# Band attention scored in windows of 256 keys with halves of a neighbour block in the two row halves of the array, and a block one with the bias skewed through memory

## The edit

- The band pattern scores, for each tile of 128 queries, the 256 keys from 64 before it to 64 behind it (192 at the two ends), and transposes seven blocks of 128 keys, four of them aligned with a query tile's own keys. The value product of a block between two query tiles is made as two products of 64 rows, one in each row half of the array: one goes to a bank of its own and VectorE adds it to the output.
- The bias is written to memory once for each of 128 rows and read back skewed; the reversed identity and its products are gone.
- In block one, the split of the weights that follow the value projection is put at other places, the shares of each head pair are made ahead of the projection steps and not between them, and the banks of the memory's transposes are turned round.
- The exponential of level 1 moves from the gate step to the step of the last level.
- The residual is transposed unscaled ahead of the cross-attention's query projection; the norm's factor goes into the scale of the exponential and into its maximum.

```diff
+            elif out == "va":
+                self.early_free = free
+                splits = [self.split_of(u, free) for u in (self.coming[i:i + 1] if i < 2 else [])]
...
-BAND = [(i, k) for i in range(TT) for k in range(max(0, i - 1), min(TT, i + 2))]
+BAND = [(n // 2, (n + 1) // 2) for n in range(2 * TT - 1)]
 OWN = [(i, i) for i in range(TT)]
 
 SCORES = (3, 4, 5, 6, 7)
 
 SCORE_PLACES = [(0, 3, 0, 0), (1, 3, 2, 0), (0, 2, 1, 0), (1, 2, 3, 0), (0, 1, 4, 0), (1, 0, 3, 3 * P), (0, 0, 1, 3 * P), (1, 1, 4, 2 * P)]
 
-BAND_PLACES = [(1, 0, 0, True), (2, 1, 0, True), (0, 2, 0, False), (3, 2, 2 * P, True)]
+WINDOW = 2 * P
+BAND_PLACES = [(0, RADIUS, WINDOW - RADIUS), (1, 0, WINDOW), (2, 0, WINDOW), (3, 0, WINDOW - RADIUS)]
...
-    near_ready = filled_by(s.add("flip", SIDE))
...
+    def split_later(n):
+        s.add("split", splits=[s.split_of(s.coming[n], s.early_free)])
+
     scores(0)
     go(steps, 16)
     shares(0)
-    mem_ready = mem_turn(range(6), (0, 1, 2))
+    mem_ready = mem_turn(range(6), (1, 2, 0))
+    split_later(2)
     weights(0)
-    mem_ready += mem_turn(range(6, KC), (0,))
+    mem_ready += mem_turn(range(6, KC), (1,))
+    split_later(3)
     steps = chain(s.bank_steps("kx", "T", "memT", ready=mem_ready, blk=0, banks_at=(0, 1, 0, 1)),
                   s.bank_steps("kx", "T", "memT", blk=1, banks_at=(0, 1, 0, 1)),
                   s.bank_steps("vx", "tok", "memT", banks=2, blk=0), s.bank_steps("vx", "tok", "memT", banks=2, blk=1))
     for p in range(1, A_HEADS // 2):
         scores(p)
         heads(p - 1)
-        go(steps, 2 if p < 3 else 1)
         shares(p)
-        go(steps, 1)
+        go(steps, 3 if p < 3 else 2)
         weights(p)
         go(steps, 1)
     s.add("reload", ready=filled_by(turned_p[-1]))
...
-    tile_by_tile(s.bank_steps("add", "tok", "mid", dst="x", blk=1), lambda tt: scale("x", tt, "evac"))
-    act_ready = norm("norm_xattn", "act")
-
-    s.gemm("qx", "T", "act", ready=act_ready, blk=0)
+    s.gemm("add", "tok", "mid", dst="x", blk=1)
+    act_ready = norm("norm_xattn", "act", of=ready())
+
+    steps = s.bank_steps("qx", "T", "act", ready=act_ready, blk=0)
+    go(steps, 1)
+    x_rstd = s.add("rms_x", counts={"rstd": 1}).rstd
+    go(steps, 16)
     half_done = ready()
     steps = s.bank_steps("qx", "T", "act", blk=1)
     go(steps, 1)
-    s.add("ca_qk", (4, 5), {"smax": 1}, h=0, ready=half_done)
+    s.add("ca_qk", (4, 5), {"smax": 1, "nmax": 1}, h=0, ready=half_done, rstd=x_rstd)
...
-        qk_banks = lambda h: (4, 5, 6) if p == 0 else (4 + h % 2,)
-        t_banks = (4, 5, 6) if p == 0 else (6,)
+        qk_banks = lambda h: (4, 5) if p == 0 else (4 + h % 2,)
+        t_banks = (4, 5) if p == 0 else (6,)
...
-            s.add("bt_pv", (7,), h=h, p=p, ready=filled_by(t) + (v_ready if h == 0 else []))
+            s.add("bt_pv", (6, 7) if p == 0 else (7,), h=h, p=p, ready=filled_by(t) + (v_ready if h == 0 else []))
...
-                elif k == "flip":
-                    pe.wait_ge(mirror_in, 16)
-                    pe.wait_ge(near_in, 16)
-                    for n in range(4):
-                        begin(SIDE[n], st.fill[n], turn)
-                        pe.matmul(psum[:, SIDE[n], :], mirror[:], near_back[:, 2 * n:2 * n + 2, :].rearrange("q h j -> q (h j)"),
-                                  start=True, stop=True).then_inc(bank_done[SIDE[n]], 1)
...
+                        rows = y if st.of in (None, "opening") else x
+                        mm = pe.transpose(psum[:, n, tt * P:tt * P + P], rows[:, tt, c * P:c * P + P], ident[:])
...
-                        mm = pe.transpose(psum[:, b, n % 4 * P:n % 4 * P + P], src[:, n * P:n * P + P], ident[:])
+                        c0 = n * P + (RADIUS if st.p == 0 else 0)
+                        mm = pe.transpose(psum[:, b, n % 4 * P:n % 4 * P + P], src[:, c0:c0 + P], ident[:])
...
-                        for i, n, c0, ends in BAND_PLACES:
-                            b = st.banks[n]
-                            if c0 == 0:
-                                begin(b, st.fill[n], turn)
-                            ks = [kt for q_, kt in BAND if q_ == i]
-                            mm = pe.matmul(psum[:, b, c0:c0 + P * len(ks)], q_b[:, st.h, i * P:i * P + P],
-                                           k_b[:, st.h, ks[0] * P:(ks[-1] + 1) * P], start=True, stop=True)
-                            if ends:
+                        for i, lo, w in BAND_PLACES:
+                            b = st.banks[i // 2]
+                            if i % 2 == 0:
+                                begin(b, st.fill[i // 2], turn)
+                            c0, k0 = i % 2 * WINDOW + lo, i * P - RADIUS + lo
+                            mm = pe.matmul(psum[:, b, c0:c0 + w], q_b[:, st.h, i * P:i * P + P], k_b[:, st.h, k0:k0 + w],
+                                           start=True, stop=True)
+                            if i % 2 == 1:
...
-                    begin(7, st.fill[0], turn)
+                    for b, fill in zip(st.banks, st.fill):
+                        begin(b, fill, turn)
                     wait_ready(pe, st.ready, turn)
-                    blocks = blocks_of(st.p)
-                    for i in range(TT):
-                        ks = [kt for q_, kt in blocks if q_ == i]
-                        for kt in ks:
-                            n = blocks.index((i, kt))
-                            mm = pe.matmul(psum[:, 7, i * P:i * P + P], v_b[:, kt, st.h * P:st.h * P + P],
-                                           pt_b(st)[:, n * P:n * P + P], start=(kt == ks[0]), stop=(kt == ks[-1]))
-                    mm.then_inc(bank_done[7], 1)
+                    mine = slice(st.h * P, st.h * P + P)
+                    if st.p == 0:
+                        apart, summed = (psum[:, b, :] for b in st.banks)
+                        for i in range(TT):
+                            pe.matmul(summed[:, i * P:i * P + P], v_b[:, i, mine], pt_band[:, 2 * i * P:2 * i * P + P],
+                                      start=True, stop=(i == 0))
+                            if i > 0:
+                                both = pt_band[:, (2 * i - 1) * P:2 * i * P]
+                                later = pe.matmul(apart[:, (i - 1) * P:i * P], v_b[0:RADIUS, i, mine], both[0:RADIUS], start=True, stop=True)
+                                earlier = pe.matmul(summed[:, i * P:i * P + P], v_b[RADIUS:P, i - 1, mine], both[RADIUS:P],
+                                                    start=False, stop=True)
+                        later.then_inc(bank_done[st.banks[0]], 1)
+                        earlier.then_inc(bank_done[st.banks[1]], 1)
+                    else:
+                        for i in range(TT):
+                            mm = pe.matmul(psum[:, 7, i * P:i * P + P], v_b[:, i, mine], pt_own[:, i * P:i * P + P], start=True, stop=True)
+                        mm.then_inc(bank_done[7], 1)
...
+                elif k == "rms_x":
+                    for tt in range(TT):
+                        then(act.activation(waste[:, 0, :], x[:, tt, :], ACT.Square, accum_out=sumsq[:, tt:tt + 1]))
+                    rms(slice(0, TT), D, rstd_made)
...
-                    for n in range(2):
-                        act.wait_ge(lev_diff, 2 * n + 2)
-                        act.activation(ex_g[:], ex_g[:], ACT.Exp, scale=1.0 / G_NORM).then_inc(lev_exp, 1)
-                elif k == "flip":
-                    for n in range(0, 4, 2):
-                        act.wait_ge(bank_done[SIDE[n]], at(st.fill[n], turn, 1))
-                        act.activation(near[:, 2 * n:2 * n + 2, :].rearrange("q h j -> q (h j)"), psum[:, SIDE[n], :], ACT.Copy
-                                       ).then_inc(bank_free[SIDE[n]], 1)
+                    act.wait_ge(lev_diff, 2)
+                    act.activation(ex_g[:], ex_g[:], ACT.Exp, scale=1.0 / G_NORM).then_inc(lev_exp, 1)
                 elif k == "level":
-                    n = st.n + 2
+                    n = st.n + 2 if st.n < len(LEVELS) else 1
...
-                                             bias=nmax[:, st.h, tt:tt + 1], accum_out=den[:, st.h, tt:tt + 1])
+                                             bias=nmax[:, st.h, tt:tt + 1], scale=rstd[:, tt:tt + 1], accum_out=den[:, st.h, tt:tt + 1])
...
-                        dve.tensor_copy(dst[:, 4 * P:8 * P], psum[:, b, :]).then_inc(bank_free[b], 1)
+                        dve.tensor_copy(dst[:, 4 * P:7 * P], psum[:, b, 0:3 * P]).then_inc(bank_free[b], 1)
...
-                                      negate=True).then_inc(smax, 1)
+                                      negate=True).then_inc(max_x, 1)
+                    dve.wait_ge(max_x, at(st.nmax, turn, 1))
+                    dve.wait_ge(rstd_made, at(st.rstd, turn, 1))
+                    dve.tensor_tensor(nmax[:, st.h, :], nmax[:, st.h, :], rstd[:, 0:TT], ALU.mult).then_inc(smax, 1)
...
-                        for i, b_n, c0, _ in BAND_PLACES:
```

(65 more changed lines are left out.)

## What the kernel has to compute

```python
def first_block(...):
    h = rms_norm(x, norm_mix)
    qa, ka, va, qg, kg, vg, glr, rg = split(h @ w_in)
    o_a = moba_attention(qa, ka, va, rp_table)   # causal, bias by relative position
    o_g = gla_chunked(qg, kg, vg, log_a)         # gated linear attention
    x = x + concatenate([o_a, o_g]) @ w_out
    h = rms_norm(x, norm_xattn)
    m = rms_norm(mem, norm_mem)
    qx, (kx, vx) = h @ w_xq, split(m @ w_xkv)
    s = einsum('bthd,bmhd->bhtm', qx, kx) * X_HEAD_DIM ** -0.5
    x = x + (softmax(s) @ vx) @ w_xo
    ...
ATTN_PATTERNS = ((128, 1), (512, 4), (2048, 16))   # window, dilation; 4 heads of 128 each
def dilated_window_attention(q, k, v, dilation, radius):
    # position p attends to p + j*dilation, j in [-radius, radius]
    ...
    valid = (jnp.abs(qpos - kpos) <= radius) & (kpos >= 0) & (kpos < L)
    s = jnp.where(valid, einsum('bdnqhe,bdnkhe->bdnhqk', qb, kw) * scale, MASK_VALUE)
    p = jnp.exp(s - max(s)); denom = sum(p)
    o = einsum('bdnhqk,bdnkhe->bdnhqe', p, vw) / denom
```

## Where the time went without the edit

| | |
|---|---|
| time, median of 3 runs | 1607.02 us (1606.9 to 1608.57) |
| profiled execution, its own time | 1608.28 us |
| its span | 1606.5 us |
| TensorE (PE) busy | 1577.8 us, 98% |
| PE weight load (PEld) busy | 1314.8 us, 82% |
| VectorE (DVE) busy | 994.3 us, 62% |
| ScalarE (ACT) busy | 664.8 us, 41% |
| GpSimd (POOL) busy | 482.4 us, 30% |
| TensorE in the chain that ended last | 81% of the span |
| TensorE's longest waits at a norm's transposes (line 1338) | 0.9 us on x_tok in two places, 0.9 us on y_tok |
| GpSimd idle ahead of its first level product | 16.34 us |

### Profiler output for the unedited kernel

How to read it: one execution, slowest core, us unless ns; L and a number is a source line. 1 busy time by engine, 2 the same in 40 slices (tenths; PEclk the granted TensorE clock), 3 DMA queues, 4 the chain that set the end, 5 groups by cost and what they waited for, 6 DMA issues and landing times.

```text
span 1606.5 us, 21180 instructions
## 1 busy us (share of the span) xinstructions
PE 1577.8 (98%) x7809; PEld 1314.8 (82%) x7809; DVE 994.3 (62%) x1171; ACT 664.8 (41%) x1095; POOL 482.4 (30%) x279
## 2 busy tenths in 40 slices
PE   8999999999999999999999999999999999999998
PEld 7778788887778878788888898988887988888886
DVE  4354676444467777776664656467345687777775
ACT  5252455333354444343533434443323554434442
POOL 1342000000035777763220000020014037777731
PEclk9999999999999999999999999999999999999999
DMA  6222125321232222314232222243334332213133
GB/s 235 85 87 74 50 75 166 118 79 53 95 103 105 105 106 69 140 40 150 81 105 79 73 76 90 79 147 118 105 98 164 129 112 87 84 63 127 70 118 117
DMA packets 44390, 162.84 MB, mean 101 GB/s; under 512 B 5192, under 2 KB 5536, under 8 KB 43664
## 3 DMA queue, kind: packets, MB, share of 16 engines
q1 hardware_dynamic: 40752, 144.89, 27.5%
q0 software_dynamic: 3552, 16.78, 3.0%
HBM read 157.37 MB, written 4.28 MB: 101 GB/s over the span
## 4 chain that ended last, share of the span: by engine, by line
PE 81%; DVE 8%; DMA 4%; ACT 3%; issue 3%; POOL 1%; DVEq 0%; SPq 0%; ACTq 0%; POOLq 0%
PE banks L1193 25%; PE banks L1194 24%; PE banks L1195 24%; DMA w_raw<-in_weights 4%; DVE w_lo L1895 3%; ACT w_hi L1585 2%; PE banks L1547 1%; PE banks L1498 1%; PE banks L1516 1%; PE banks L1372 1%; DVE nmax L2163 1%; PE banks L1338 1%; PE banks L1415 1%; PE banks L1528 1%; PE banks L1310 0%
## 5 line engine op out<-in xcount | busy, mean ns | idle before, releaser
L1895 DVE TENSOR_TENSOR w_lo<-w_raw,w_hi 128x1024 fp32r<-128x1024 f32 x216 | 285.2, 1326 | 221.1 <-ACT w_hi L1585 219.8
L1193 PE MATMUL banks<-act_hi,w_hi 128*128 128x512 f32 (+1 forms) x1088 | 413.5, 380 | 3.2 <-DVE act_lo L2052 2.9
L1195 PE MATMUL banks<-act_hi,w_lo 128*128 128x512 f32 (+1 forms) x1088 | 409.9, 377 | 0.0
L1194 PE MATMUL banks<-act_lo,w_hi 128*128 128x512 f32 (+1 forms) x1088 | 409.9, 377 | 0.0
L1585 ACT ACTIVATE w_hi<-w_raw 128x1024 fp32r<-128x1024 f32 x216 | 227.2, 1059 | 267.8 <-DMA w_raw<-in_weights 207.2
L1193 PEld LDWEIGHTS banks<-act_hi,w_hi 128*128 128x128 f32 x1088 | 204.8, 188 | 41.8 <-issue 2.3
L1195 PEld LDWEIGHTS banks<-act_hi,w_lo 128*128 128x128 f32 x1088 | 204.8, 188 | 37.8
L1194 PEld LDWEIGHTS banks<-act_lo,w_hi 128*128 128x128 f32 x1088 | 204.9, 188 | 36.3
L1193 PE MATMUL banks<-w_hi,a_hi 128*128 128x512 f32 x400 | 158.2, 396 | 3.4 <-DVE sums_y L1986 1.5
L1194 PE MATMUL banks<-w_lo,a_hi 128*128 128x512 f32 x400 | 155.8, 390 | 0.0
L1195 PE MATMUL banks<-w_hi,a_lo 128*128 128x512 f32 x400 | 155.8, 390 | 0.0
(11 more groups left out here) (358 smaller groups left out, 2410.3 us busy)
## 6 DMA issues: line engine op xcount, KB each, us to landing
w_raw<-in_weights SPq DMA_DIRECT2D x216, 512.0 KB, 3.6
w_down<-in_weights SPq DMA_DIRECT2D x48, 512.0 KB, 6.6
wide<-share_dram POOLq DMA_DIRECT2D x3, 1024.0 KB, 6.9
x_tok<-in_x SPq DMA_DIRECT2D x4, 512.0 KB, 5.6
w_first<-in_weights SPq DMA_DIRECT2D x4, 512.0 KB, 8.7
x_tok<-in_x POOLq DMA_DIRECT2D x1, 2048.0 KB, 13.3
x_dram<-x_tok POOLq DMA_DIRECT2D x1, 2048.0 KB, 9.3
x_tok<-x_dram POOLq DMA_DIRECT2D x1, 2048.0 KB, 8.8
```

Source lines behind the costliest of these rows:

```text
L1193: pe.matmul(out_ap, lhs[0], rhs[0], start=start, stop=False)
L1194: pe.matmul(out_ap, lhs[0], rhs[1], start=False, stop=False)
L1195: return pe.matmul(out_ap, lhs[1], rhs[0], start=False, stop=stop)
L1895: dve.tensor_tensor(w_lo[:, slot, :], landed(kind, raw), w_hi[:, slot, :], ALU.subtract).then_inc(lo_w, 1)
```

## On the chip

New time over old: 0.9976, so close to no change.

The kernel takes 1603.68 us (median, 1602.82 to 1604.72) where the kernel before took 1607.03 us beside it. The ratio is 0.9976, with a 95% interval from 0.9969 to 0.9983: faster by 0.24%, some 3.9 us by the ratio. The profiled executions span 1606.5 us before and 1602.5 us after.

A forecast was written before the change was run, and what follows sets the result against it. The prediction took TensorE as the bound, busy 1577.8 of 1606.5 us. Gains of 3.6 + 3.0 + 1.5 + 2.5 + 4 + 1, or 15.6 us, less some 2.5 us for new short waits, gave 1594 us, between 1589 and 1602.

The forecast's parts named there:

- the term of 2.5 us for new short waits: Whole kernel: some 2.5 us set against the 15.6 us of gains, for short waits the change would newly bring.
- its way to end slower: Block one's head pairs: ScalarE and VectorE release two alternating banks late, about 6 us in each of three, 1614 us; chance 0.05.
- the value products of the band: Band, each head: four whole blocks and three row-half pairs, each pair costing about one block; some 2.5 us less.
- The reversing products of the bias: Position bias: its four reversing products go from TensorE's queue, 3.6 us less.
- The memory's transposes: Idle 3.9 us behind the value weights' split; with 1.6 us on causal shares, 4 of 5.5 us credited.
- The waits on the shares: Transposes of the causal shares, idle 1.6 us behind VectorE; part of the 5.5 us of which 4 were credited.
- The band's scores and transposes: Band: 896 key columns a head for 1280, some 3.0 us less; three of ten transposed blocks go, 1.5 us.
- The residual transposed unscaled: Residual transposed before its scale is known: worth 1 us at most, estimated from the short waits there.

## Afterwards

### Why the prediction was wrong

The prediction said 1594 us, 13 us faster, within 1589 to 1602. The kernel became 0.24% faster, about 4 us, and took 1603.68 us. The direction was right, and two terms were wrong by about 6 and 4 us.

**The main cause of the small gain: a new order on VectorE that cost 6 us on TensorE.** The change makes each head pair's softmax shares ahead of the weight split instead of behind it, to spare TensorE waits of 0.65 and 0.91 us. The prediction credited these waits and set 2.5 us in all against the change for new short waits. In fact the split then frees its raw weight buffer about 2.5 us later, the next transfer lands later, and ScalarE waits for it with the copies of the transposed shares queued behind. In the profiled execution TensorE stands 2.65 us before the third pair's scores, and afterwards its granted clock is 0.50 for some 10 us: the scores take 5.45 us where they take 2.96 at full clock, and the value products 4.39 where they take 2.40. With only VectorE's order put back the kernel took 1598.02 us, 0.39% or 6.3 us less, with the clock at 1.00 throughout that stretch. That experiment shows the cause and the total.

The failed step is the term of 2.5 us for new short waits: the path from VectorE's order through the release of the weight buffer, the transfer and ScalarE's queue to TensorE was not followed, and by itself it cost 6.3 us. The prediction did name the move of the shares as its way to end slower, at a chance of 0.05, but by another path, two alternating banks released late, about 6 us in each of three pairs. One pair of three had the long wait, and it came through the weight buffer; that the whole loss is also about 6 us is chance.

The half clock explains less of it than the one profile suggests. With only the order of the band's value products changed, which leaves this stretch as it was, the clock recovered sooner, the fourth pair's scores waited 2.18 us instead, and they began at 242.71 us, against 243.00. And executions of the changed kernel with mean clocks of 0.996 and 0.999 differ by 1 us, not by 4.8. The pace here is mostly set by the late copies, and TensorE meets it either at half clock or waiting. The Trainium skill, in "TensorE: Matmul & The Clock Gate", section "Part 1: The HAM clock gate", says that the array's clock has two levels and that the lower one is where it falls when it isn't kept busy; the traces agree, with windows at 0.50 and 1.00 in which the same work takes 5.45 and 2.96 us.

**The second cause: the value products of the band got dearer, not cheaper.** The prediction took a pair of row halves at the price of one whole block, from a place in the same kernel where 32 half records cost 2.1 us, and expected 2.5 us less over four heads. That place runs only halves, pair after pair; here a pair stands between whole blocks. Measured, one head takes 2.64 us instead of 2.15 to 2.23, so 1.6 to 2.0 us more in all, a miss of some 4 us. With whole blocks first and all pairs after them (which leaves out one addition of the computation) it takes 1.85 us, with an order between that leaves out nothing 2.24: every change between whole-array and half-array products costs 0.18 to 0.20 us, and there are six a head. One weight load takes 0.19 us in the records. The load of the first pair is recorded at 872.73 us, together with its product, and that of the first whole block 0.22 us ahead of its product (871.97 and 872.19 us). That the price is a weight load which isn't hidden at a change fits these figures, but no run isolates it. The Trainium skill, in "TensorEngine Tiling (Array Packing)", section "Key Properties", says that a change of tiling mode drains the engine; by that rule the six changes had a price, and the trace agrees that they have one.

**The reversing products of the bias: right, and a wait went with them.** 3.6 us were expected; the stretch got 5.6 us shorter, because a wait of 1.74 us for a weight split just ahead of the products went too. TensorE shows no wait for the bias, which now takes another trip through memory.

**The memory's transposes: about right in size.** Of 5.5 us of waits 4 were credited. The lead grows by 3.7 us there, and with the splits put back to their old places the kernel was 0.21% or 3.4 us slower. Part of it is clock: before, the 3.86 us wait was followed by a window at 0.58. The waits on the shares, 1.6 of the 5.5 us, went as well, but the order that removed them is the one that cost 6.3 us, and one of 0.76 us came at the first head pair.

**The band's scores and transposes: nearly right.** 3.0 and 1.5 us were expected. A head's scores take 1.48 us instead of 1.97 and its transposes 0.68 instead of 1.01, so 2.0 and 1.3 us over four heads. Of the score columns 30% went and of the scores' time 25%.

**The residual transposed unscaled: right in sign, about a quarter of the size.** 1 us was expected. From the first of these transposes to the cross-attention's first scores it is 32.84 us before and 32.59 after (323.16 to 356.00 and 322.39 to 354.98 us), so some 0.25 us are gained. The waits there stayed: 0.46 us on the residual, which is one of the two places that make the 0.9 us of the page before, and 0.95 us behind the transposes. The 1.4 us of lead that are lost between the last pair's scores and the cross-attention lie ahead of it. Most of it is a wait of 1.47 us for the low part of a weight at 281 us, and with VectorE's order in the head pairs put back TensorE waits for no weight there, though it arrives 5 us earlier. So this loss, too, comes with the new order.

### What to carry to other kernels

When two pieces of work change places on an engine with time to spare, follow what each frees: here a weight split held back by 2.5 us delayed a transfer, the transfer held up another engine's queue, and the bottleneck engine waited. Before a stretch at half clock is called a cost, look whether the engine would have waited in that time: here it would, for the most part. Price packed half-array products by the number of changes between shapes and not by the columns alone, and put products of one shape together, as far as the accumulation in a bank allows it.

### What the runs showed of the hardware

- A change between whole-array and row-half products costs 0.18 to 0.20 us (a head of 2.64, 2.24 and 1.85 us with six, four and two changes). Within one shape passes follow at 0.107 us, though one weight load is recorded with 0.19 us.
- The clock's answer to a wait is uneven. After 2.65 us it was 0.50 for about 10 us; after 2.35 us (splits in their old places) and 2.87 us (value products regrouped) the next window showed 0.57 and 0.64, and the one after it 1.00; two waits of 0.76 and 1.22 us close together left it at 1.00.
- A lower clock need not cost its share of the time. Twelve executions of the changed kernel had mean clocks from 0.996 to 0.999 and took 1602.82 to 1604.72 us, about 1 us more at the lowest clock than at the highest. Where the third pair ran at half clock for 10 us the fourth pair didn't wait; where the clock recovered sooner it waited 1.78 us (splits in their old places) and 2.18 us (value products regrouped).
